# A hybrid decoder layer on eight cores: the state-space stage cut in two and its second part placed elsewhere, and scaled index scores

## What was changed

The stage `S` keeps its first six items (convolutions, silu, cumulative sums, C times B). Its rest is a new stage `X` with ten items for each of the two tiles (k = 0 to 9 and 10 to 19), and `ST` is part of it. `X(p)` leaves part 3 of step p; its first ten items are woven into part 1 of step p+1 (over `I(p+1)` and `U(p-1)`), the next nine into the first half of part 2, and the last comes after `F`. X takes banks 2 and 3, then 1 and 3, of the tensor `be`; U therefore takes two banks in turn instead of four, and D works through the eight blocks of one half of its columns, then of the other. `AN` is two items, a tile each, with one input buffer instead of two; a load of x is issued only when ACT is done with the tile before. Buffers: `aT` no longer shares its place; dt, a and silu(z) are doubled; xbcT, mixT and xt are halved; the ring of weight blocks has 5 slots instead of 6; the fourfold copies of the identity and of the causal mask are read as one copy four times. On DVE each row of scores is multiplied by a power of two before the bisection (a pass over all but the last 128 columns, and the last 128 together with the causal mask), so the steps are constants: the second operation on a step's two numbers adds a constant itself, and the third one, L1253, is gone.

```diff
-N_RING = 6
+N_RING = 5
...
-    I4 = take(BF16, [128, 4, 128])
-    negl4_bf = take(BF16, [128, 4, 128])
+    negl_bf = take(BF16, [128, 128])
+    I4 = ident_bf.unsqueeze(1).broadcast_to([128, 4, 128])
+    negl4 = negl_bf.unsqueeze(1).broadcast_to([128, 4, 128])
...
-    xt = take(F32, [128, 2, 1024])
+    xt = take(F32, [128, 1024])
...
-    xbcT = [take(BF16, [128, 8, 259]) for _ in range(2)]
-    sz = take(F32, [128, 2, 512])
+    xbcT = take(BF16, [128, 8, 259])
+    sz = [take(F32, [128, 2, 512]) for _ in range(2)]
...
-    mixT = [take(BF16, [128, 8, 256]) for _ in range(2)]
+    mixT = take(BF16, [128, 8, 256])
...
-    aT_base = cur[0]
     aT = take(BF16, [128, 32, 256])
-    aT_end = cur[0]
-    cur[0] = aT_base
...
-    def amid(inner, outer):
-        return outer[0:len(outer) // 2] + inner + outer[len(outer) // 2:]
+    def s_X(p, lo, hi):
+        return cut("X", p, 20)[lo:hi]
 
     order = []
     for p in range(NP + 2):
         pa = p + 1 if p + 1 < NP and not first(p + 1) else -1
+        up, dn = cut("U", p - 2, 16), cut("D", p - 2, 16)
         if first(p) or p >= NP:
-            order += amid(cut("AN", p, 1) + cut("ST", p - 1, 1),
-                          weave(s_AT(p - 1), cut("U", p - 2, 16) + cut("D", p - 2, 16))) + cut("F", p - 2, 1)
+            order += weave(s_AT(p - 1), weave(up, s_X(p - 1, 0, 10)) + weave(dn[0:8], s_X(p - 1, 10, 19))
+                           + cut("AN", p, 2) + dn[8:16])
+            order += cut("F", p - 2, 1) + s_X(p - 1, 19, 20)
             order += s_mix(p - 1, p if p < NP else -1)
-            order += s_I(p) + cut("T", p, 1) + cut("AN", pa, 1) + cut("SN", p, 1)
-            order += weave(cut("S", p, 15), s_mix(-1, pa))
+            order += s_I(p) + cut("T", p, 1) + cut("AN", pa, 2) + cut("SN", p, 1)
+            order += weave(cut("S", p, 6), s_mix(-1, pa)[0:9]) + s_mix(-1, pa)[9:]
         else:
-            order += amid(cut("ST", p - 1, 1), weave(s_I(p), cut("U", p - 2, 16))) + cut("T", p, 1)
-            order += amid(cut("AN", pa, 1) + cut("SN", p, 1), weave(s_AT(p - 1), cut("D", p - 2, 16)))
-            order += cut("F", p - 2, 1)
-            order += weave(cut("S", p, 15), s_mix(p - 1, pa))
+            order += weave(weave(s_I(p), up), s_X(p - 1, 0, 10)) + cut("T", p, 1)
+            both = weave(s_AT(p - 1), dn)
+            h = len(both) // 2
+            order += weave(both[0:h], s_X(p - 1, 10, 19))
+            order += weave(both[h:], cut("AN", pa, 2) + cut("SN", p, 1))
+            order += cut("F", p - 2, 1) + s_X(p - 1, 19, 20)
+            order += weave(cut("S", p, 6), s_mix(p - 1, pa)[0:9]) + s_mix(p - 1, pa)[9:]
...
-            blocks.append((BLK_DN + k, p_dn, 16 * p + k + 1))
+            blocks.append((BLK_DN + 2 * (k % 8) + k // 8, p_dn, 16 * p + k + 1))
...
+        def stage_X(p, k):
+            a, u, k = k // 10, 2 * p + k // 10, k % 10
+            lo, hi = ((2, 3), (1, 3))[a]
+            if k == 0:
+                pe.wait_ge(o_a, p + 1)
+                for b2, bk in enumerate((lo, hi)):
+                    pe.wait_ge(*b_free[bk])
+                    e.matmul(out=bb(bk), lhsT=ident_bf, rhs=negl4, start=True, stop=True)
+                    for hh in range(4):
+                        h = 4 * b2 + hh
+                        mm = e.matmul(out=bb(bk)[:, hh * 128:(hh + 1) * 128],
+                                      lhsT=a_sb[p % 2][:, a, h:h + 1].broadcast_to([128, 128]), rhs=U128,
+                                      start=False, stop=True, skip_group_check=True)
+                    mm.then_inc(p_L, 1)
+                    b_free[bk] = (a_L, 8 * u + 4 * b2 + 4)
+            elif k == 2:
+                pe.wait_ge(*b_free[hi])
+                pe.wait_ge(a_BC, 4 * (p + 1))
+                pe.wait_ge(a_Hbf, u)
+                pe.wait_ge(o_init, 3 + 2 * (p // NPS))
+                for g in range(2):
+                    mm = e.matmul(out=bb(hi)[:, g * 256:(g + 1) * 256], lhsT=BCT[:, 2 + g, a * 128:(a + 1) * 128],
+                                  rhs=Hbf[:, 4 * g:4 * g + 4, :], start=True, stop=True)
+                mm.then_inc(p_yoff, 1)
...
+            elif k == 4:
+                pe.wait_ge(*b_free[lo])
+                pe.wait_ge(o_X, u + 1)
+                for h in range(8):
+                    pe.wait_ge(o_WT, 2 * u + h // 4 + 1)
+                    mm = e.matmul(out=bb(lo)[:, h * 64:(h + 1) * 64], lhsT=WT[:, h, :], rhs=X_sb[:, h, :],
+                                  start=True, stop=True)
+                mm.then_inc(p_y, 1)
+                b_free[lo] = (a_y, u + 1)
...
-            pe.wait_ge(*b_free[k % 4])
+            pe.wait_ge(*b_free[k % 2])
...
-            fg, nh = k // 2, k % 2
+            fg, nh = k % 8, k // 8
...
+        def stage_AN(p, a):
+            u = 2 * p + a
+            act.wait_ge(d_x, 16 * (u + 1))
+            act.wait_ge(p_xT, u - 1)
+            act.wait_ge(p_hnT, 2 * turned_before(p))
+            e.activation(out=xb[:, a, :], in_=xt, func=AF.Square, accum_out=ss[:, a:a + 1]).then_inc(a_xnorm, 1)
+            act.wait_ge(a_xnorm, 3 * u + 1)
+            e.activation(out=sd[:, a:a + 1], in_=ss[:, a:a + 1], func=AF.Ln, scale=1.0 / 1024,
+                         bias=eps).then_inc(a_xnorm, 1)
+            act.wait_ge(a_xnorm, 3 * u + 2)
+            e.activation(out=rstd[:, a:a + 1], in_=sd[:, a:a + 1], func=AF.Exp, scale=-0.5).then_inc(a_xnorm, 1)
+            act.wait_ge(a_xnorm, 3 * u + 3)
+            e.activation(out=xb[:, a, :], in_=xt, func=AF.Copy, scale=rstd[:, a:a + 1]).then_inc(a_xb, 1)
...
+        def stage_X(p, k):
+            a, u, k = k // 10, 2 * p + k // 10, k % 10
+            lo, hi = ((2, 3), (1, 3))[a]
+            if k in (0, 1):
+                act.wait_ge(o_negcs, p + 1)
+                act.wait_ge(o_WT, 2 * u)
+                act.wait_ge(p_L, 2 * u + k + 1)
+                for hh in range(4):
+                    h = 4 * k + hh
+                    e.activation(out=rL[:, h, :], in_=bb((lo, hi)[k])[:, hh * 128:(hh + 1) * 128], func=AF.Exp,
+                                 bias=negcs[:, a, h:h + 1]).then_inc(a_L, 1)
+            elif k == 2:
+                act.wait_ge(p_yoff, u + 1)
+                act.wait_ge(o_y, 2 * u)
+                e.activation(out=flat(yoff_sb), in_=bb(hi), func=AF.Copy).then_inc(a_yoff, 1)
...
+            elif k == 8:
+                act.wait_ge(o_y, 2 * (u + 1))
+                act.wait_ge(p_ssdT, u - 1)
...
+                act.wait_ge(o_H, u + 1)
+                act.wait_ge(p_yoff, u + 1)
+                e.activation(out=flat(Hbf), in_=flat(H_sb), func=AF.Copy).then_inc(a_Hbf, 1)
...
+                    e.tensor_scalar(out=m2.bitcast(I32), in0=m.bitcast(I32), scalar1=0x7F800000, scalar2=None,
+                                    op0=ALU.bitwise_and).then_inc(v_max, 1)
+                    dve.wait_ge(v_max, 3 * q + 2)
+                    e.tensor_scalar(out=sc.bitcast(I32), in0=m2.bitcast(I32), scalar1=-1, scalar2=0x7E800000,
+                                    op0=ALU.mult, op1=ALU.add).then_inc(v_max, 1)
+                    dve.wait_ge(v_max, 3 * q + 3)
+                    e.tensor_scalar(out=S2[:, a, 0:nn - 128], in0=S2[:, a, 0:nn - 128], scalar1=sc, scalar2=None,
+                                    op0=ALU.mult)
+                    e.scalar_tensor_tensor(out=Sd, in0=Sd, scalar=sc, in1=tri, op0=ALU.mult,
+                                           op1=ALU.add).then_inc(v_T, 1)
...
-                    e.scalar_tensor_tensor(out=uw, in0=cnt, scalar=float(topk) - 0.5, in1=wtab[:, :, k], op0=ALU.is_ge,
-                                           op1=ALU.mult).then_inc(v_uw, 1)
+                    e.tensor_scalar(out=uw, in0=cnt, scalar1=float(topk) - 0.5, scalar2=2 * w, op0=ALU.is_ge,
+                                    op1=ALU.mult).then_inc(v_uw, 1)
                     dve.wait_ge(v_uw, t + 1)
-                    dve.wait_ge(v_thp, t + q + 1)
-                    e.tensor_tensor(out=thr, in0=uw, in1=thp, op=ALU.add).then_inc(v_th, 1)
-                    dve.wait_ge(v_th, t + q + 2)
-                    e.tensor_tensor(out=thp, in0=thr, in1=wtab[:, :, k + 2], op=ALU.subtract).then_inc(v_thp, 1)
+                    e.scalar_tensor_tensor(out=thr, in0=thr, scalar=-w, in1=uw, op0=ALU.add,
+                                           op1=ALU.add).then_inc(v_th, 1)
...
+        def stage_X(p, k):
+            a, u, k = k // 10, 2 * p + k // 10, k % 10
+            xs = xs_tok[:, a, :].rearrange("p (a b) -> p a b", a=8)
+
+            def heads(t):
+                return t.unsqueeze(2).broadcast_to([128, 8, 64])
+
+            if k == 0:
+                pool.wait_ge(a_xs, u + 1)
+                pool.wait_ge(p_y, u)
+                e.tensor_tensor(out=X_sb, in0=xs, in1=heads(dt_sb[p % 2][:, a, :]), op=ALU.mult).then_inc(o_X, 1)
+            elif k in (1, 2):
+                b2 = k - 1
+                gtb = GT_sb[:, 2 * a + b2, :].unsqueeze(1).broadcast_to([128, 4, 128])
```

(18 more changed lines are left out.)

345 lines of the change are left out of this document (123 added, 222 removed).

## What the kernel has to compute

```python
u = rms_norm(h, norm_pre_mix)
q, k, v, qi, ki, wi, z, xbc, dt = split(u @ w_in)
# sparse attention: index scores choose 256 keys for each query
score = sum_h wi[t,h] * relu(qi[t,h] . layer_norm(ki)[s]) / 8     # causal
idx = top_k(score, 256);  attn = softmax(q.k[idx]/8 + t5_bias) @ v[idx]
# state-space mixer: conv + silu on x, B, C; chunks of 128 tokens
cb = (C @ B^T) * exp(segsum(dt * A));   y_diag = cb @ (x * dt)
state = exp(sum) * state + B^T @ (x * dt * decay);  y_off = (C @ state) * exp(cumsum)
ssd = norm((y_diag + y_off + x * d_skip) * silu(z))
h = h + rms_norm(concat(attn, ssd) @ w_out)
f = square(relu(rms_norm(h) @ w_mlp_up)) @ w_mlp_down
h = h + rms_norm(f)
```

## Baseline

| | |
|---|---|
| median of 3 runs | 3215.54 us (3206.93 to 3259.99) |
| the profiled execution | 3214.04 us; span of its slowest core 3212.5 us, the other cores from 3192.2 us |
| PE busy | 2257.5 us, 70% of the span |
| DVE busy | 1782.5 us, 55% |
| ACT busy | 1557.5 us, 48% |
| POOL busy | 1126.2 us, 35% |
| DMA | 526.46 MB, mean 164 GB/s |

### Profiler output for the unedited kernel

How to read it: one execution, slowest core, us unless ns; L and a number is a source line. 1 busy time by engine, 2 the same in 40 slices (tenths; PEclk the granted TensorE clock), 3 DMA queues, 4 the chain that set the end, 5 groups by cost and what they waited for, 6 DMA issues and landing times.

```text
span 3212.5 us, 46294 instructions; the slowest of 8 cores (3192.2 to 3212.5 us)
## 1 busy us (share of the span) xinstructions
PE 2257.5 (70%) x14573; PEld 1381.4 (43%) x14573; DVE 1782.5 (55%) x3138; ACT 1557.5 (48%) x2687; POOL 1126.2 (35%) x931
## 2 busy tenths in 40 slices
PE   1002669696978877686687879786968787785767
PEld 0002445454545453543435555545444453533424
DVE  1000176476786969799200537384867969799100
ACT  2212564646455454645445454645455554645441
POOL 0221342525253341524323353525152431615223
PEclk9999789897979888898888989888979888897887
DMA  6998236464545442442344656555545543442445
GB/s 188 314 324 298 95 112 203 145 203 145 185 150 177 145 157 98 158 144 92 109 150 161 217 166 194 179 165 162 178 145 171 164 151 114 145 123 79 121 143 183
DMA packets 141040, 526.46 MB, mean 164 GB/s; under 512 B 15361, under 2 KB 18433, under 8 KB 138754
## 3 DMA queue, kind: packets, MB, share of 16 engines
q1 hardware_dynamic: 134210, 498.86, 49.6%
q0 software_dynamic: 6592, 24.64, 1.9%
HBM read 480.45 MB, written 42.99 MB: 163 GB/s over the span
## 4 chain that ended last, share of the span: by engine, by line
PE 49%; ACT 14%; DVE 13%; DMA 8%; issue 8%; POOL 7%; ACTq 0%; SPq 0%; DVEq 0%; POOLq 0%
PE be L780 13%; PE be L793 11%; DVE arena L1244 7%; PE be L521 5%; DMA arena<-w_down 5%; PE be L758 4%; PE al L622 4%; DVE arena L1211 3%; PE al L638 3%; PE al L619 2%; ACT arena L970 1%; POOL arena L1383 1%; DMA arena<-w_in 1%; PE al L675 1%; POOL arena L1392 1%
## 5 line engine op out<-in xcount | busy, mean ns | idle before, releaser
L1244 DVE TENSOR_SCALAR_CACHE_REDUCE arena<-arena 128x384 int8<-128x384 f32 (+6 forms) x728 | 1045.5, 1473 | 0.6 <-issue 0.6
L1211 DVE SCALAR_TENSOR_TENSOR arena<-arena 128x512 f32<-128x512 f32 (+3 forms) x320 | 260.6, 818 | 789.8 <-ACT arena L957 769.9
L780 PE MATMUL be<-arena 128*128 128x256 bf16 x4096 | 514.6, 285 | 68.6 <-ACT arena L942 67.2
L970 ACT ACTIVATE arena<-al 128x1024 bf16<-128x1024 f32 x272 | 278.5, 1024 | 497.6 <-PE al L622 330.2
L793 PE MATMUL be<-arena 128*128 128x512 bf16 x2048 | 492.9, 389 | 0.0
L780 PEld LDWEIGHTS be<-arena 128*128 128x128 bf16 x4096 | 406.3, 102 | 168.0 <-issue 98.2
L1420 POOL TENSOR_TENSOR arena<-arena 128x512 bf16<-128x512 f32 x256 | 295.4, 1154 | 414.5 <-ACT arena L1110 414.5
L1403 POOL TENSOR_TENSOR arena<-arena 128x512 bf16<-128x512 f32 x32 | 40.6, 1268 | 861.2 <-ACT arena L979 861.2
L793 PEld LDWEIGHTS be<-arena 128*128 128x128 bf16 x2048 | 205.6, 100 | 257.9 <-issue 40.6
L1110 ACT ACTIVATE arena<-be 128x512 f32<-128x512 f32 x256 | 152.7, 597 | 249.8 <-PE be L780 231.5
L521 PE MATMUL be<-arena 128*128 128x256 bf16 x2048 | 266.7, 290 | 8.1 <-ACT arena L1084 5.4
(11 more groups left out here) (177 smaller groups left out, 3321.3 us busy)
## 6 DMA issues: line engine op xcount, KB each, us to landing
arena<-wblk SPq DMA_DIRECT2D x752, 512.0 KB, 4.4
arena<-x SPq DMA_DIRECT2D x64, 512.0 KB, 7.1
arena<-w_up SPq DMA_DIRECT2D x8, 2048.0 KB, 36.2
arena<-w_down SPq DMA_DIRECT2D x8, 2048.0 KB, 37.0
out<-arena SPq DMA_DIRECT2D x32, 512.0 KB, 3.7
arena<-w_in SPq DMA_DIRECT2D x8, 1408.0 KB, 20.3
wblk<-arena POOLq DMA_DIRECT2D x20, 512.0 KB, 12.1
wblk<-arena POOLq DMA_DIRECT2D x8, 1024.0 KB, 18.4
```

The costliest lines, as they stand in the source:

```text
L780: mm = e.matmul(out=bb(k % 4)[:, f * 256:(f + 1) * 256], lhsT=wv[:, kc, f * 128:(f + 1) * 128], rhs=hnT[:, kc, :], start=(kc == 0), stop=( ...
L970: e.activation(out=flat(E_sb[n % 2]), in_=ab(0, 2), func=AF.Exp, scale=0.125).then_inc(a_E, 1)
L1211: e.scalar_tensor_tensor(out=Sc, in0=rr[n % 2][:, half, 0:wd], scalar=wI[p % 2][:, a, h:h + 1], in1=pert[:, c:c + wd] if h == 0 else Sc, o ...
L1244: e.tensor_scalar(out=junk8[:, a, 0:n], in0=S2[:, a, 0:n], scalar1=thr[:, a:a + 1], scalar2=None, op0=ALU.is_ge, op1=ALU.add, accum_out=cn ...
```

## Expected

PE was taken as near full in parts 1 and 2, part 3 as a chain through three engines, DVE as the bound at sequence ends. Step terms summed to -56 from 3214: 3158 us, own range 3125 to 3195, overall 3075 to 3235.

## On the chip

Change in run time: -3.2%.

The changed kernel takes 3109.1 us (median of 4 runs, 3106.4 to 3169.2), the kernel before, on the same chip, 3237.8 (3206.9 to 3325.3). Ratio 0.968, 95% interval 0.965 to 0.971: 3.2% faster, where 1.8% was forecast. The comparisons leave out executions in which some cores ran at a lower granted clock; experiments 3 and 8 had one undisturbed execution each, and their times stand without an interval (that of 8 is supported by the undisturbed four cores of its three others, which ended at 3037.0 to 3041.9 us).

The account below looks back on a forecast made before the run.

Parts of the forecast that it names:

- Part 3: Last part of a step: loses X's products and the wait for POOL's WT; -11.5 us (-8 to -17).
- Part 1 of the long steps: Steps 13 and 14: turn-taking of DVE and POOL gives 46.1 and 49.8 us, +6 and +9.
- Part 1 of the short steps: Step 10: 37.5 us against 37.3, 0 to +1.
- the turns: Part 1: DVE's sums and POOL's operations take turns, so their times add; 37.5, 46.1, 49.8 us in steps 10, 13, 14.
- POOL's list: Rival (0.11): X's operations between POOL's squares wait for ACT and pace part 1, 57 us in every step; 3323 us.
- Part 2: Middle part: 3.3 us more products, 2 of held-up exponentials, 2 regained by the split norm; +3 us (0 to +7).
- the ring: Rival (0.13): five slots of weight blocks run short if part 3's loads take 10 us; 3 us a step, 3198 us.
- The bisection: On DVE: dropping L1253 saves only its POOL hold-up, 4.3 us a pair; X's leaving 2.5, scaling costs 1.3; -5.5.
- Step 1: Nothing there covers X: +6.5 and -11.5 us, -5 in the sum.
- The ends: AT(7) and the program's end: X's products 6.6 us and couplings 1.5, +8 each; steps 0 and 8, -8 each.
- Part 3 gives all it can: Rival (0.25): ACT reaches the norm in time, turns do not hold part 1; 12 steps gain 5.5 more; 3083 us.
- the freed threshold operation: Rival (0.06): the bisection's L1247 also escapes POOL's hold-up, 3.9 us a pair, counting mainly at steps 7 and 15; 3145 us.

Follow-up runs that it names:

- Experiment 3: The changed kernel with three of DVE's four weighted sums of a unit cut to 32 columns instead of up to 512; 3054.4 us.
- experiment 8: The changed kernel with z's products put ahead of the transposes of O2 and O(4), the second norm, one item later; 3042.6 us.
- Experiment 6: The changed kernel with the last four items of tile 0's state-space part moved from part 1 to part 2, steps 4-7 and 12-15; 3084.7 us.
- experiment 1: The kernel before with only the scaled scores and the bisection of two small operations; 3205.2 us, ratio 0.9967.
- experiment 2: The changed kernel with the old bisection (table of steps, three small operations, no scaling pass); 3111.6 us, ratio 0.9661 to the kernel before.
- experiment 5: The changed kernel with a bisection step's two small operations cut into four on single numbers; 3087.2 us, ratio 0.9603 to the kernel before.
- experiment 7: The changed kernel with part 3 reordered so that S(1..3) stand behind O; 3094.4 us, ratio 0.962 to the kernel before.

## Afterwards

### Why the prediction was right or wrong

*Part 3, mis-sized.* Forecast -11.5 us, measured -17.6 in step 13 and -11.2 to -19.5 in steps 2 to 6 and 10 to 14. The two terms that were named came out: PE has 5.9 us fewer products there (6.6) and WT's 10.3 are gone. The new wait before O2 is 3.7 (5), and the 7.2 stayed, as the sum had it. What the step missed is the wait for F's copies: 5.6 us before, 1.2 now, since the transposes of the state-space output come ahead of it. 3.1 of these 4.4 only crossed the cut: they are part 2's wait for attention's last copy and four transposes. 1.3 are real, and 0.7 more were POOL's second wait: -5.9 - 10.3 - 0.7 - 4.4 + 3.7 = -17.6.

*Part 1 of the long steps, a hit in size, in mechanism for the larger part.* 46.3 in step 13 against 46.1, 51.9 in step 14 against 49.8. Experiment 3 shortens the sums and the part shrinks by 4.1 and 6.7 us, of the 6.4 and 11.1 that it had grown. The rest stays, as in the short steps below: PE alone, which I had at the old length, is busy 41.2 us in step 13 where it was busy 35.4. So the closeness of 46.3 is in part luck. Experiment 6 takes five operations of POOL away, but products of PE with them. The Trainium skill (SBUF — State Buffer, Who interferes with whom) says that an instruction of DVE with two inputs in SBUF, as the sums are, contends with one of GpSimd that reads SBUF. The trace agrees: POOL's 27 operations count 6 us less once the sums are short.

*Part 1 of the short steps, missed.* 41.6 in step 10 against 37.5. The sum put X's products in place of the wait for z. They are more there than I counted: the second tile's decay products, 2.2 us, stand ahead of the first D, and PE then waits 3.0 us for ACT's norm before X(9)'s transposes. It is neither the turns nor POOL's list: experiment 3 leaves the part at 40.8.

*Part 2, the right sign in step 13, a third of the size.* +1.0 against +3. Of the 3.3 us of products only 0.7 are there (PE is busy 56.4 us, before 55.7), since 2.2 of them stand in part 1. The wait for the exponentials fell from 8.4 to 5.9 us, 0.5 more than the 2 that I gave the norm in two pieces, though X's exponentials now stand there: they did not delay attention's as I had them do. The new wait of 2.7 us before the transposes is the one that crossed the cut: +0.7 - 2.5 + 2.7 is about +1.0. In step 14 part 2 is 1.4 us shorter. In step 9 it is +11.4 (31.5 us before, from the first product of D), past the 7 us that I had named as a sign of being wrong: there the upper end of the term and the ring meet, since SP stands behind the x load. That rival was priced as a general slowness of 3 us a step; it decided in one step alone, where the load had been posted far ahead, and costs 6.0 us.

*The bisection, the step that failed most.* I wrote that the third operation lies in the time that the semaphore takes anyway. It does not: a clear step lost 0.12 us of it, and what lay between the passes fell by 8 us a pair in experiment 1, the full duration, against 4.3. X's leaving, put at 2.5 us, gave 0.5 in the mean (experiment 2). With the scaling pass added and X gone, T fell by 4.9, 12.2 and 11.1 us in steps 13, 14 and 15, and by 6.6 in the mean of the 14 pairs, against 5.5: that the mean is near comes from two misses that cancel. It matters little to the time, as experiments 1 and 2 show from both sides. Nor is it why steps 6 and 14 came out at -14 and not at +1, for with the old bisection they are at -21. Step 14 has part 1 at +11.1 (+9), part 2 at -1.4 (+3) and part 3 at -16.7 (-11.5). DVE's idle time before I(14) is 5.7 us and before I(15) 2.3, never none.

*Step 1, missed.* +12.2 against -5. Its first two parts were 30.5 us and are 54.1. X's chain has nothing beside it, and each link is a wait: 11.8, 8.8 and 7.5 us in the rows above. I had priced its products, 6.6 us, and not its links, though the same chain stood in the earlier trace rows with 9.5 us for one of them.

*The ends.* AT(15) with U and D is 109.6 against 108; AT(7) is 117.5, 3 more than its term. The -6.7 of step 15 looks like a gain that the forecast lacked, but 11.4 us of it belong to the core that was read before. Steps 0 and 8 gave 27.6 us against 16; no run asks why.

*The rivals.* "Part 3 gives all it can" came nearest, for another reason than its own: ACT was not in time. POOL's list and the freed threshold operation are refuted, the second by the group above (0.355 and 0.315 us in the mean, with a longest of 2.28), and experiment 5 shows what would have freed it. POOL's list was also added up 3 us low (14 x 12 is 168, not 165), which changes nothing. The surplus of 52 us is 82 us one way and 30 the other. Part 3 of the ten steps 2 to 6 and 10 to 14 gave 165 us against 115, 50 of the 82, and it is as short with the old bisection; steps 1 and 9 and the start lie 30 us on the other side. That the time fell inside the range owes to these misses cancelling, and is luck as far as they go.

### What to carry to other kernels

Cost an operation in a chain at its whole duration unless the trace shows something else ending after it; a gap beside it is not yet cover (0.12 of 0.16 us came back in a clear step, 0.74 in one beside POOL). When a chain through three engines is moved under other work, the gain is in the waits and not in the products, and where no other work stands, as in step 1, each link comes back as a wait. A load that waits in a shared queue and a load that is posted late cost different engines; look at which one has slack in that step.

### What the runs showed of the hardware

A `tensor_scalar` of DVE on one number a partition was not held up by POOL, one on two numbers was. 1456 operations of 128x1 took at most 0.156 and 0.216 us, with a POOL operation running in 135 of the 350 stretches between two steps; 364 of 128x2 took 0.17 at the median and up to 2.28. For the first operation of a step only the shape differs. The second was a `scalar_tensor_tensor` with two tensor inputs on two numbers (up to 2.20 us) and became a `tensor_scalar`, so there the shape and the kind changed together.

The Trainium skill (VectorE: DVE Perf Modes, Mode 2×_2P) asks, for the mode with two ports, that the outermost non-unit dimension be "even (or odd and equal for src and dst)". 128x2 has such a dimension, of two, and 128x1 has none to split; that is my reading, and no trace names the mode. The Trainium skill (SBUF — State Buffer, Who interferes with whom) says that an instruction with at most one SBUF input, outside the modes with two ports, does not contend with GpSimd. The rows agree with both. The forecast named the second sentence in a rival and did not see that the shape decides.

PE's granted clock in part 3 of step 13 is a mix of its two levels (1.2 and 2.4 GHz, half and full speed), and the forecast had not priced it: 0.75 over 58.6 us in the changed kernel, 0.78 over 54.2 us in experiment 8, 0.80 over 58.4 us in experiment 7. Worked out from these means, the lower level held for about 29, 24 and 23 us. The same products are 46.5, 44.6 and 45.7 us of busy time. In experiment 8 the idle time of the part fell by 2.5 us and the busy time by 1.9, so the part is 4.4 us shorter. What moved the clock is not shown: the orders differ in the places of the products as well as of the waits.
